# C projected with both parts of the normed input as one moving side of 264 columns

**Profiler page.** The page is one execution under the profiler, slowest core; times in us unless marked ns, Lnnn a source line. Parts: engine busy times, 40 slices in busy tenths (PEclk is TensorE's granted clock), DMA queues, the critical chain, the costliest instruction groups (busy, mean ns, idle before and its releaser), DMA issues. The chain is left out here.

```text
span 829.7 us, 10272 instructions; the slowest of 8 cores (814.1 to 829.7 us)
## 1 busy us (share of the span) xinstructions
PE 765.5 (92%) x3824; PEld 640.7 (77%) x3824; DVE 607.4 (73%) x778; ACT 423.2 (51%) x607; POOL 187.9 (23%) x270
## 2 busy tenths in 40 slices
PE   3898999999999999999999987998899978599996
PEld 3897888888888888888888655886677766488885
DVE  4643996977698777967878666686787767588876
ACT  5544255632534335343442644675576655476864
POOL 1000121607134171422716461200112210000000
PEclk9998999899999999999999998898899997788899
DMA  8615112121222312132121267649010019999990
GB/s 253 209 37 156 54 55 98 51 81 53 77 64 69 103 51 85 37 102 71 51 96 51 88 212 242 200 115 298 19 52 1 1 35 289 345 322 333 336 316 25
DMA packets 30161, 106.50 MB, mean 128 GB/s; under 512 B 4000, under 2 KB 4384, under 8 KB 29984
## 3 DMA queue, kind: packets, MB, share of 16 engines
q1 hardware_dynamic: 29088, 102.70, 38.6%
q0 software_dynamic: 1024, 3.15, 1.4%
HBM read 103.22 MB, written 2.62 MB: 128 GB/s over the span
## 5 line engine op out<-in xcount | busy, mean ns | idle before, releaser
L189 DVE TENSOR_TENSOR w_lo<-w_raw,w_hi 128x1024 fp32r<-128x1024 f32 x117 | 148.0, 1291 | 70.3 <-ACT w_hi L185 69.4
L199 PE MATMUL proj<-hT_hi,w_hi 128*128 128x512 f32 x384 | 156.8, 408 | 3.3 <-DVE w_lo L189 2.2
L185 ACT ACTIVATE w_hi<-w_raw 128x1024 fp32r<-128x1024 f32 x117 | 120.5, 1058 | 66.9 <-PE proj L201 36.7
L200 PE MATMUL proj<-hT_lo,w_hi 128*128 128x512 f32 x384 | 153.7, 400 | 0.0
L201 PE MATMUL proj<-hT_hi,w_lo 128*128 128x512 f32 x384 | 153.1, 399 | 0.0
L737 DVE SCALAR_TENSOR_TENSOR conv_sum<-conv_in,vec,conv_sum 128x1024 f32<-128x1024 f32 x96 | 128.9, 1343 | 3.4
L199 PEld LDWEIGHTS proj<-hT_hi,w_hi 128*128 128x128 f32 x384 | 73.6, 192 | 19.8 <-DVE w_lo L189 2.3
L201 PEld LDWEIGHTS proj<-hT_hi,w_lo 128*128 128x128 f32 x384 | 73.6, 192 | 16.9
L200 PEld LDWEIGHTS proj<-hT_lo,w_hi 128*128 128x128 f32 x384 | 73.7, 192 | 15.7
L529 POOL TENSOR_TENSOR conv_in<-conv_in,vec 128x14 f32<-128x14 f32 x48 | 12.4, 257 | 249.5 <-ACT conv_in L634 249.5
L685 ACT ACTIVATE conv_sum<-conv_sum 128x1024 f32<-128x1024 f32 x24 | 25.5, 1063 | 74.4 <-DVE conv_sum L737 74.4
(11 more groups left out here) (340 smaller groups left out, 1803.6 us busy)
## 6 DMA issues: line engine op xcount, KB each, us to landing
w_raw<-in_stream SPq DMA_DIRECT2D x126, 512.0 KB, 5.6
w_raw_more<-in_stream SPq DMA_DIRECT2D x47, 512.0 KB, 9.2
n_x<-in_x SPq DMA_DIRECT2D x8, 512.0 KB, 8.9
group_rows<-in_rows POOLq DMA_DIRECT2D x8, 256.0 KB, 3.9
scratch_y<-y_off POOLq DMA_DIRECT2D x8, 128.0 KB, 2.9
probs<-scratch_y SPq DMA_DIRECT2D x1, 1024.0 KB, 11.1
n_row<-in_rows SPq DMA_DIRECT2D x1, 512.0 KB, 6.6
conv_sum<-in_rows SPq DMA_DIRECT2D x1, 512.0 KB, 6.4
```

The source lines that it names most:

```text
L185: self.nc.scalar.activation(self.hi_of(n)[:], self.raw_of(n)[:], ACT.Copy).then_inc(self.hi_done, 1)
L189: self.nc.vector.tensor_tensor(self.lo_of(n)[:], self.raw_of(n)[:], self.hi_of(n)[:].bitcast(F32), ALU.subtract).then_inc(self.lo_done, 1)
L199: pe.matmul(out, a[0], b[0], start=start, stop=False)
L200: pe.matmul(out, a[0], b[1], start=False, stop=False)
```

**Starting point.**

| | before |
|---|---|
| time, median of 2 runs | 830.24 us (829.68 to 830.81) |
| profiled execution | 831.38 us, span of the slowest core 829.7 us |
| spans of the 8 cores | 814.1 to 829.7 us |
| mean granted TensorE clock of the cores | 0.941 to 0.958 of full speed |
| TensorE busy | 765.5 us, 92% |
| VectorE busy | 607.4 us, 73% |
| ScalarE busy | 423.2 us, 51% |

**Computes.**

```python
h = rms_norm(x, norm_mix_pre[l])
proj = h @ w_in[l].astype(h.dtype)
z, xbc, dt_raw, q_lat, kv_lat, k_rope, gate_lin = split_cols(proj, IN_SPLITS)
xbc = jax.nn.silu(centred_depthwise_conv(xbc, conv_w[l], conv_b[l]))
xs, Bm, Cm = split_cols(xbc, (SSM_D_INNER, SSM_N_GROUPS * SSM_D_STATE, SSM_N_GROUPS * SSM_D_STATE))
...
y_f = ssd_chunked(xh, dt_f, a_f, Bm, Cm)
y_b = flip(ssd_chunked(flip(xh), flip(dt_b), a_b, flip(Bm), flip(Cm)))
y = y_f + y_b + d_skip[l].astype(f32)[:, None] * xh
y = y.reshape(b, s, SSM_D_INNER) * jax.nn.silu(z.astype(f32))
...
# then attention, the merge of both branches, and the MLP
```

**Modification.** hT's hi and lo parts become one tensor whose rows are 14 columns longer at the front, so that the own tokens (behind 2 edge columns) begin at 64 bytes of a row of 1040 columns. The first matmul of each k takes the own 132 columns of both parts as one moving side, [2, 132], into 264 columns of PSUM; w_lo·h_hi is added to the first 132. ScalarE copies the second 132 columns to SBUF in one piece, VectorE adds them to the first, and then multiplies the two edges by their masks. The buffer is free for z with VectorE's addition. The scratch memory for software DMA descriptors is set to 8192 bytes.

```diff
+FRONT = 16 - EDGE
...
+        c_cross = sb("c_cross_terms", [P, CW])
...
-        left, right = ps("ps_own", [P, HALF])[:, 0:GW], ps("ps_chunk", [P, HALF])[:, 0:GW]
+        own = ps("ps_own", [P, HALF])
+        left, right = own[:, 0:GW], ps("ps_chunk", [P, HALF])[:, 0:GW]
...
-                    nc.scalar.activation(c_in[:, EDGE:EDGE + P], left[:, EDGE:EDGE + P], ACT.Copy)
-                    nc.scalar.activation(c_in[:, 0:EDGE], left[:, 0:EDGE], ACT.Copy, scale=vec[:, V_LEFT:V_LEFT + 1])
-                    nc.scalar.activation(c_in[:, P + EDGE:CW], left[:, P + EDGE:CW], ACT.Copy,
-                                         scale=vec[:, V_RIGHT:V_RIGHT + 1]).then_inc(left_done, 1)
+                    nc.scalar.activation(c_cross[:], own[:, CW:2 * CW], ACT.Copy).then_inc(c_part, 1)
...
                 g = at(s, 1)
                 if g is not None:
+                    dve.wait_ge(c_part, g + 1)
+                    nc.vector.tensor_tensor(c_in[:], own[:, 0:CW], c_cross[:], ALU.add).then_inc(left_done, 1)
                     dve.wait_ge(left_done, 2 * g + 1)
+                    for cols, mask in ((slice(0, EDGE), V_LEFT), (slice(P + EDGE, CW), V_RIGHT)):
+                        last = nc.vector.tensor_scalar(c_in[:, cols], c_in[:, cols], vec[:, mask:mask + 1], None, ALU.mult)
+                    last.then_inc(c_joined, 1)
+                    dve.wait_ge(c_joined, g + 1)
                     if g:
                         dve.wait_ge(cT_done, g)
                     conv(c_sum[:], lambda k: c_in[:, k:k + P], 24 + g, c_conv)
...
-                    last = three(pe, left[:, 0:CW], [t[:, k, :] for t in tile], [t[:, k, 0:CW] for t in hT], k == 0, k == KT - 1)
+                    pe.matmul(own[:, 0:2 * CW].rearrange("p (n c) -> p n c", n=2), tile[0][:, k, :], hT_pair[:, :, k, 0:CW],
+                              start=k == 0, stop=False)
+                    last = pe.matmul(own[:, 0:CW], tile[1][:, k, :], hT[0][:, k, 0:CW], start=False, stop=k == KT - 1)
...
-                keep["hT"] = [sb(f"hT_{n}", [P, KT, HC], F32R, hidden) for n in ("hi", "lo")]
+                both = sb("hT", [P, 2, KT, FRONT + HC], F32R, hidden)
+                keep["hT_pair"] = both[:, :, :, FRONT:FRONT + HC]
+                keep["hT"] = [both[:, n, :, FRONT:FRONT + HC] for n in range(2)]
...
-    nc = bacc.Bacc("TRN2", target_bir_lowering=False, num_devices=CORES)
+    nc = bacc.Bacc("TRN2", target_bir_lowering=False, num_devices=CORES, dynamic_dma_scratch_size=8192)
```

More of the change, by code:

```diff
@@ L395, in stage_ssd @@
         w, hT, kvtok, qlat, ident, tri, ones, vec = (keep[n] for n in ("w", "hT", "kvtok", "qlat", "ident", "tri", "ones", "vec"))
-        sine, cosine = keep["sine"], keep["cosine"]
+        sine, cosine, hT_pair = keep["sine"], keep["cosine"], keep["hT_pair"]
         pad = sb("conv_in", [P, TT, CW])
@@ L440, in stage_ssd @@
         turned_mm, tok_done, left_done = sem("unit_turned"), sem("tok_done"), sem("left_done")
-        c_conv, cT_done, bT_done, z_done = sem("c_conv"), sem("cT_done"), sem("bT_done"), sem("z_done")
+        c_part, c_joined, c_conv, cT_done, bT_done, z_done = sem("c_cross_copied"), sem("c_parts_joined"), sem("c_conv"), sem("cT_done"), sem("bT_done"), sem("z_done")
         gate_sum, gate_done, gate_out = sem("gate_sum"), sem("gate_done"), keep["gate_out"]
```

**Predicted.** TensorE, 90% busy or more in nearly every slice of the projections, was taken as the limit. 830.2 - 6.4 (shorter C) + 2.5 (z's wait in group 0) gave about 826.3 us; predicted 826.0 us, range 820.5 to 831.0.

**Outcome.** The edit hardly moved the run time (+0.5%).

| | before | after |
|---|---|---|
| time, median | 830.92 us (34 runs) | 834.96 us (35 runs) |
| ratio after to before | | 1.005, 95% interval 1.0037 to 1.0064 |
| span of the profiled execution, slowest core | 829.7 us | 835.9 us |
| TensorE busy | 765.5 us, 3824 matmuls | 760.7 us, 3760 matmuls |
| VectorE busy | 607.4 us | 615.4 us |

The kernel is slower by 4 us; the forecast was 4 us faster (826.0 us where the two runs known then gave 830.2 us).

A forecast was written before the change was run, and what follows sets the result against it.

The forecast's parts named there:

- All on TensorE's path: C's projection: each triple of matmuls goes from 0.33 to 0.23 us, saving 6.4 us, all of it on TensorE's path.
- Its extra 1 us of work fits in its idle time: Later groups: VectorE reaches C some microseconds before TensorE comes to z, so the join's extra work there costs nothing.
- z's wait in group 0: Group 0: z waits for VectorE's join and starts 1.7 us later instead of 0.8 us earlier, giving back 2.5 us.
- The price of the pair: C's projection: one matmul of 264 and one of 132 columns take 0.23 us, against 0.33 us for three of 132.
- The call on the layout: Matmuls reading hT: the new address of the input rows should bring nothing, counted as zero.
- The other side: C and z: two-piece matmul no faster per column (0.22 us for 264), join holds z, mostly in group 0; 833 us.

**Why the prediction was wrong.**

- **"All on TensorE's path" failed, and it is the main step.** The forecast took TensorE's 90% busy as proof that it sets the pace, and booked the shorter C as 6.4 us of time. C did become shorter, 0.78 us a group. But between C and z VectorE runs down an ordered list without a pause (the unit's convolution, a weight split, C's convolution, the decay, the sums of the states), TensorE waits for the last of it, and that list starts from the end of the projection ahead of C. In groups 4 and 5 TensorE and VectorE reached that point within 0.1 us of each other, and in group 3 TensorE already waited 0.84 us. With the shorter C alone, C's join and cross terms left out, the stretch from C of group 3 to z of group 7 went from 215.3 to 213.8 us, not down by 3.9, and in groups 3 to 5 nothing at all was gained.
- **"Its extra 1 us of work fits in its idle time" failed.** It was said of the join in the later groups, since VectorE reaches C some microseconds before TensorE comes to z. It does (6 us before, in group 5), but those 6 us are full of work that TensorE waits for. The join and masks take 0.72 us and stand ahead of it, so z starts 0.72 us later from C in groups 3 to 5. VectorE's idle time lies elsewhere: it was busy for 170.2 of that stretch's 215.3 us before the change. With the join kept and C's 24 matmuls put back, the stretch took 217.5 us, against 217.3 us with the whole change. The Trainium skill, TensorE: Matmul & The Clock Gate, section "Architectural detail: the array is 16× 32×32, not 1× 128×128", states that the queues of ScalarE and VectorE are strictly first in, first out. By that rule idle time later in the list can't help, and the trace agrees: the sums start 5.74 us later where C starts 5.01 us later.
- **z's wait in group 0 was seen, and its size missed.** The forecast gave back 2.5 us for it (1.7 us of delay and the 0.8 us that C saves), from the one core where z was latest already. On all eight cores z of group 0 now starts 21.2 us after VectorE's first operation; before, it was 19.6 us on that core and 17.0 to 18.6 us on the others. From C to z the median of the cores rose by 4.8 us. Freeing z by a copy of ScalarE takes the wait away but recovers only about 2 us, since TensorE then waits for VectorE in group 1. Up to C of group 3 the medians went from 160.5 to 163.7 us.
- **The price of the pair held.** 0.23 us was forecast for the 264 and 132 columns, 0.24 us measured.
- **The call on the layout held.** Rows of 1040 columns, whose own tokens begin at 64 bytes, changed nothing: with the layout alone the stretch from C of group 3 to z of group 7 took 215.3 us, as before.
- **The other side was named for half a reason.** The forecast's slower case (833 us; 835 us was measured) had the pair gain nothing per column, and the join hold z in group 0 and a little in others. The pair was as fast as hoped; it is VectorE's list, longer by the join, that held TensorE.

The main cause of the 4 us: the join of 0.72 us on VectorE ahead of work that TensorE waits for, in a stage in which VectorE's list already reached TensorE just in time. The two traces book 3.2 us up to C of group 3, where z of group 0 waits for the join (4 us on core 0), and 1.9 us behind it. Up to C of group 3 the change takes 162.4 to 164.2 us, the join alone 163.3 to 163.6, the shorter C alone 159.6 and 160.3 us, and the kernel before 159.2 and 161.4 us, all on cores of the same mean granted clock, 0.98. The proof from the other side: with C's join and convolution moved behind the sums of the states, the stretch from C of group 3 to z of group 7 took 209.8 us with the pair and 213.4 us with three matmuls, so the pair gained 3.6 of its 3.9 us. That move loses more in the first three groups (164.8 us with three matmuls and 166.8 us with the pair, instead of 160.5) than it gains behind them, and the two kernels are 2.4 and 2.0 us slower than the kernel before, so it isn't a better kernel as it stands.

**What to carry to other kernels.**

An engine that is always busy need not be what sets the time: before booking a saving on it, find the next point at which it waits for another engine, and compare the two arrival times from a common start. The saving is worth no more than the time by which the other engine arrives first. Where that is nothing, as here in three groups of five, any work added to the other engine ahead of that point costs its full length, however idle that engine is elsewhere. Work moved to another engine is judged by its place in that engine's list, not by busy shares.

**What the runs showed of the hardware.**

- Matmuls of 132 columns in a row follow each other at 0.11 us, and of 256 columns at 0.12 us: from 132 to 256 columns the length of the moving side hardly changes the pace. In the pair the 264-column matmul is followed after 0.17 us, the 132-column one after 0.06 us. The Trainium skill, TensorE: Matmul & The Clock Gate, section "LDWEIGHTS (loading the stationary operand)", gives columns / 1.2 ns for a weight load, an estimate of 107 ns for 128 columns, and by it two loads take 0.21 us. The trace's 0.11 us a matmul of 132 columns agrees with it; the pair's 0.24 us is 0.03 us more.
- 512 columns follow at 0.23 us at full granted clock, with the moving side in hT or in a weight tile, and with hT's rows of 1026 or of 1040 columns.
- The waits nearly add up: 0.82 us from the join, 0.84 us from the pair, 1.56 us from both in group 5.
- With C's convolution moved behind the sums of the states, TensorE idled 5.6 us in group 1. On core 0 its granted clock was 0.51 of full speed, about the lower of its two levels (1.2 of 2.4 GHz), over 7 us that begin in that wait, and 0.82 over 15.5 us soon after, with TensorE busy throughout.
